# Order of the first loads in a two-layer diffusion trunk on eight cores: two weight blocks moved behind x, the position table moved between the halves of x

## The edit

GpSimd's memset of `KTp` moves ahead of its loads. Its queue then waits until the parameters `pk` have landed, issues the first four blocks (`ada` 0 to 3), waits until the second half of x has landed, and only then issues the other two that have no predecessor (Q and `ada` 4). In SyncE's queue the position table `ctab` (642 KB) moves from behind the second half of x to between the halves. Everything else stays.

```diff
         def load_free(q, e, upto):
 
             while load_free.n < len(order) and before[load_free.n] <= upto:
+                load_next(q, e, 1)
+
+        def load_next(q, e, count):
+
+            for _ in range(count):
                 i = load_free.n
                 pl, _, pname = order[i]
                 s, j = slot_of[i], before[i]
@@ sp_program
             for tb in range(2):
                 for kc in range(8):
                     e.dma_start(out=xT[:, kc, tb * 512:(tb + 1) * 512], in_=xT_d[kc * 128:(kc + 1) * 128, tb * 512:(tb + 1) * 512]).then_inc(*tick(f"ld_x0{tb}", kc, by=16))
-            e.dma_start(out=ctab[:], in_=ctab_d).then_inc(*tick("ld_tab", 0, by=16))
+                if tb == 0:
+                    e.dma_start(out=ctab[:], in_=ctab_d).then_inc(*tick("ld_tab", 0, by=16))
             e.dma_start(out=flags[:], in_=flags_d).then_inc(*tick("ld_c", "flags", by=16))
@@ pool_program
             e.dma_start(out=onesb[:], in_=cmat_d[4]).then_inc(*tick("ld_pool", "onesb", by=16))
+            e.memset(ap=bufs[0].ret.KTp[:], constant=0.0)
+            q.wait_ge(*at("ld_pk", 1))
+            load_next(q, e, 4)
+            q.wait_ge(*at("ld_x01", 7))
             load_free(q, e, -1)
@@
-                e.memset(ap=B.ret.KTp[:], constant=0.0)
-                if (l, g) == (0, 0):
+                if (l, g) != (0, 0):
+                    e.memset(ap=B.ret.KTp[:], constant=0.0)
+                else:
                     load_free(q, e, place[0, 0, ("ada", 3)])
                     pool_small(q, e)
                     q.wait_ge(*at("act_h", 0, 0, 1, 1, 7))
```

## What the kernel has to compute

```python
def trunk_layer(x, mod, states, p, pos):
    sh1, sc1, g1, sh2, sc2, g2 = jnp.split(mod[:, None, :].astype(x.dtype), 6, axis=-1)
    h = rmsnorm(x, p['norm1_g']) * (1.0 + sc1) + sh1
    mix, new_states = mixer(h, states, p, pos)      # proj = h @ w_in -> q, k, v, g, z, xbc, dt, xl, gl
    x = x + g1 * mix
    h = rmsnorm(x, p['norm2_g']) * (1.0 + sc2) + sh2
    x = x + g2 * conv_ffn(h, p)
    return x, new_states

# reference(), for each layer l
mod_ctx = (jax.nn.silu(c_ctx) @ w_ada[l] + b_ada[l])[None, :]
mod_lat = jax.nn.silu(c) @ w_ada[l] + b_ada[l]
```

## Baseline

| | before |
|---|---|
| time, median of 3 | 1939.09 us (1938.89 to 2007.47) |
| the profiled execution's own time | 1935.77 us |
| its span, slowest core | 1934.2 us |
| spans of the 8 cores | 1911.8 to 1934.2 us |
| TensorE busy | 1429.9 us (74%) |
| VectorE busy | 1232.6 us (64%) |
| ScalarE busy | 902.8 us (47%) |
| GpSimd busy | 381.3 us (20%) |
| bytes moved by DMA | 156.52 MB, mean 81 GB/s |

### Profiler output for the unedited kernel

How to read it: one execution, slowest core, us unless ns; L and a number is a source line. 1 busy time by engine, 2 the same in 40 slices (tenths; PEclk the granted TensorE clock), 3 DMA queues, 4 the chain that set the end, 5 groups by cost and what they waited for, 6 DMA issues and landing times.

```text
span 1934.2 us, 29908 instructions; the slowest of 8 cores (1911.8 to 1934.2 us)
## 1 busy us (share of the span) xinstructions
PE 1429.9 (74%) x10338; PEld 946.4 (49%) x10338; DVE 1232.6 (64%) x1902; ACT 902.8 (47%) x1518; POOL 381.3 (20%) x410
## 2 busy tenths in 40 slices
PE   0576754579998976468897684457899898646997
PEld 0244542338885444337744453233788544433773
DVE  0676487847995216657957657783799622665784
ACT  0633763445554136535553367344655413644552
POOL 2341006510000030430014300561000003042000
PEclk9987976989999988688999797698899999867999
DMA  9757201083314566049654520107322445104965
GB/s 153 175 102 133 51 6 42 1 137 71 62 35 78 95 112 115 17 72 171 113 105 82 108 52 6 42 1 126 72 55 53 75 81 96 17 17 64 171 112 161
DMA packets 49955, 156.52 MB, mean 81 GB/s; under 512 B 13840, under 2 KB 21904, under 8 KB 40592
## 3 DMA queue, kind: packets, MB, share of 16 engines
q0 software_dynamic: 27072, 130.65, 39.3%
q1 hardware_dynamic: 22736, 23.96, 3.9%
HBM read 271.83 MB, written 13.39 MB: 147 GB/s over the span
## 4 chain that ended last, share of the span: by engine, by line
PE 37%; DVE 25%; issue 17%; ACT 7%; POOL 5%; DMA 5%; SPq 2%; DVEq 1%; POOLq 0%; ACTq 0%
PE psd L864 12%; DVE uacc L1647 9%; DVE actT L1637 4%; PE psd L831 4%; DMA wbuf<-wpk 4%; PE psd L733 3%; PE psd L536 2%; PE psd L689 2%; SPq L433 2%; POOL X L1703 2%; PE psd L566 2%; PE psd L849 2%; DVE cacc L1417 2%; PE psd L641 1%; DVE As L1533 1%
## 5 line engine op out<-in xcount | busy, mean ns | idle before, releaser
L849 PE MATMUL psd<-h2T,wbuf 128*128 128x258 bf16 x4224 | 481.9, 275 | 47.2 <-DVE h2T L1386 46.6
L849 PEld LDWEIGHTS psd<-h2T,wbuf 128*128 128x128 bf16 x4224 | 410.1, 98 | 119.1 <-issue 56.8
L387 POOL DMA_DIRECT2D wbuf<-wpk x168 | 89.5, 537 | 1266.7 <-PE psd L849 514.4
L864 PE MATMUL psd<-actT,wbuf 128*128 128x512 bf16 x1056 | 239.1, 389 | 20.2 <-DVE uacc L1649 20.2
L1598 DVE SCALAR_TENSOR_TENSOR xT<-psd,modT,xT 128x512 f32<-128x512 f32 x96 | 72.1, 751 | 246.2 <-PE psd L864 162.9
L1649 DVE SCALAR_TENSOR_TENSOR uacc<-psd,pk,uacc 128x512 f32<-128x512 f32 x264 | 198.2, 751 | 28.8 <-DVE uacc L1647 1.8
L1229 ACT ACTIVATE uacc<-psd,pk 128x512 f32<-128x512 f32 x264 | 195.2, 767 | 44.1 <-PE psd L849 43.4
L1647 DVE SCALAR_TENSOR_TENSOR uacc<-psd,pk,uacc 128x512 f32<-128x512 f32 x264 | 196.5, 744 | 26.1 <-ACT uacc L1229 26.1
L864 PEld LDWEIGHTS psd<-actT,wbuf 128*128 128x128 bf16 x1056 | 105.4, 100 | 151.4 <-issue 32.5
L1217 ACT ACTIVATE uacc<-uacc 128x512 f32<-128x512 f32 x132 | 83.2, 630 | 192.1 <-DVE uacc L1649 192.1
L733 PE MATMUL psd<-X,cmat 128*128 128x384 f32 x192 | 91.4, 634 | 51.8 <-POOL X L1703 51.8
(11 more groups left out here) (217 smaller groups left out, 2112.7 us busy)
## 6 DMA issues: line engine op xcount, KB each, us to landing
wbuf<-wpk POOLq DMA_DIRECT2D x72, 1024.0 KB, 14.1
wbuf<-wpk POOLq DMA_DIRECT2D x32, 704.0 KB, 8.3
wbuf<-wpk POOLq DMA_DIRECT2D x24, 768.0 KB, 7.9
wbuf<-wpk POOLq DMA_DIRECT2D x32, 256.0 KB, 5.3
xT<-xT SPq DMA_DIRECT2D x24, 256.0 KB, 8.9
yT<-yo SPq DMA_DIRECT2D x24, 256.0 KB, 2.1
o_ssd<-Sst SPq DMA_DIRECT2D x24, 192.0 KB, 2.0
wbuf<-wpk POOLq DMA_DIRECT2D x8, 512.0 KB, 7.1
```

What stands on the lines that cost most here:

```text
L849: ins = e.matmul(out=pair(pd[u % 4])[:, s2, 0:258], lhsT=wv[:, kc, j * 128:(j + 1) * 128], rhs=B.h2T[:, kc, 2 * p + s2, :], start=(kc == 0 ...
L864: ins = e.matmul(out=ps[i % RING[l, g]][:, :], lhsT=wv[:, kc, :], rhs=B.actT[:, kc, tb * 512:(tb + 1) * 512], start=(kc == 0), stop=(kc == ...
```

## On the chip

The kernel needs nearly the same time, 0.42% less.

| | before | changed |
|---|---|---|
| median | 1940.34 us (6 runs) | 1930.47 us (6 runs, 1929.15 to 1934.72) |
| ratio of the times | | 0.9958, 95% interval 0.9943 to 0.9973 |
| the profiled execution's own time | 1935.77 us | 1934.72 us |
| its span, slowest core | 1934.2 us | 1933.2 us |
| mean of its eight spans | 1923.8 us | 1920.2 us |

The kernel is 0.42% faster, about 8 us; the interval allows 5 to 11 us. The profiled execution of the changed kernel is the slowest of its six, so its span alone shows too little.

A forecast was written before the change was run, and what follows sets the result against it. The prediction took the DMA engines as the bound: x's second half landing 9 to 12 us earlier, under 1 us from VectorE, less 1 to 2 us for held blocks, gives 9.5 us off 1939.1: 1929.5 us, range 1922.5 to 1936.5.

The forecast's parts named there:

- What the two blocks cost: DMA ahead of x: removing Q and `ada` 4, 1.84 MB at 164 GB/s times 0.959, saves about 10.7 us.
- The table ahead of the second half: DMA queue of x: `ctab`, 0.66 MB at 318 GB/s, put ahead of x's second half, costs 2.1 us.
- won on VectorE: Last 2.35 us wait before `hT`: the earlier table takes VectorE's work off it, under 1 us.
- The late start of the weights: Start of the kernel: four blocks start some 7 us later, x fills most of that time; 0 to 2 us net loss.
- the size of the shift: Landing of x's second half: 49 to 52 us instead of 61.5, that is 9 to 12 us earlier.
- where the loss came back: After x: the two held blocks share the engines with constants, rope tables and x's third part; 1 to 2 us taken off.
- The sum: Whole kernel: all terms together give 9.5 us off 1939.1 us.

## Looking back

### Why the prediction was right, and where a step missed

The prediction was 1929.5 us, 9.5 us less than before; the changed kernel took 1930.5 us. By the ratio 0.9958 that is 0.42%, about 8 us.

**The main cause.** Two weight blocks, that of the Q projection and one of the modulation (`ada` 4), no longer stand ahead of the second half of x. Put alone into the kernel before, that hold brought the second half of x from 58.8 to 47.3 us (mean of eight cores), the first activation that makes `hT` (the normalised x that the projections read) from 72.8 to 61.5 us, and the kernel to 1929.2 us (ratio 0.9912, interval 0.9871 to 0.9953). With everything else of the change kept and only the hold taken out, the half came at 62.0 us and the time was that of before (ratio 1.0015, interval 0.9974 to 1.0057).

**What the two blocks cost.** The prediction reckoned 10.7 us: 1.84 MB at the 164 GB/s of the casting queue (the queue of the weight loads), times its share of 0.959. Here it slipped, since 164 GB/s is already the rate at full share (4.41 MB in 28 us, by 0.959). Without the second factor it is 11.2 us. Measured: 11.5 us with the hold put alone into the kernel before, and 11.2 us between the changed kernel and the changed kernel without the hold, so 160 to 164 GB/s.
**Why x waited at all.** In the trace before, from 12 to 40 us, the two queues drained 647 and 648 packets, one for one, but a casting packet took 664 ns of an engine (95.9% of 16 engines over 28 us, by 647) and carried up to 8 KB, while the other queue spent its turns on the packets of a few bytes of the condition vector and on the parameters: 4.41 MB against 0.21 MB. The Trainium skill, page "DMA: Bandwidth & Descriptors", section "Queues, rings and completion order", says that each DMA engine goes round robin between the queues it has work for, a packet at a time; the 647 to 648 agree. With the weights held until the parameters were in, x used its turns from the start: 969 packets and 2.16 MB in the same stretch, 512 of them before 16 us and then 457 against 458 of the weights. That did not help its second half. The engines are full either way, and what counts is the work queued ahead of and beside the last transfer that compute waits for.

**The table ahead of the second half.** Predicted 2.1 us lost at the landing; measured 2.0 us, since with the table put back behind x the half came at 48.8 us instead of 50.8. Predicted under 1 us won on VectorE; measured 0.7 us: `hT` starts 13.3 us behind the landing with the early table and 14.0 us with the late one. Moving the table is a net loss of 1.3 us at `hT`, not a part of the gain.

**The late start of the weights.** Predicted 0 to 2 us; measured 1.4 us at the landing, with the wait for the parameters taken out. x fills the DMA engines only from about 8 us: in the changed kernel the share over the first 10 us is 0.52, and 0.70 without the wait.

**The step that missed: the size of the shift.** The prediction expected the second half at 49 to 52 us, which held (50.8), but called that 9 to 12 us earlier. It was 8.0 us earlier (11.5 less 2.0 less 1.4, within rounding), and 8.7 us at `hT`. The 61.5 us it started from belong to the slowest core alone, which was also the latest of all eight to get x; the mean core had the half at 58.8 us. After the change the eight cores lie within 1.1 us of each other (50.1 to 51.2 us), before it within 5 us. The difference of the prediction's own terms, 10.7 less 2.1 less 0 to 2, would have given 6.6 to 8.6 us.

**The second miss: where the loss came back.** The prediction took off 1 to 2 us for the held blocks, which would crowd the rope tables and come late for Q. Neither happened in the changed kernel: the rope tables landed at 54 us and were needed at 76 us, and the whole 8.7 us of `hT` are still there at the first K result. That crowding is real only with the table behind x, where they landed at 73 to 77 us and cost 0.4 us. What came back was 1.9 us at the V projection (8.7 us ahead at K, 6.9 us behind V), and the held blocks are not what took it: with the hold taken out of the changed kernel the way from K to V is as long (23.8 us, against 23.9 with it and 22.1 before). With the hold alone it is 23.0 us. That 1.9 us lie in the predicted 1 to 2 us is luck.

Two things are seen in the 1.9 us. One is that the V block took 14.3 us from issue to landing on the mean core, against 12.3 before, and TensorE waited for it up to 3.0 us on seven cores, against 2.5 and 2.2 us on two cores before. The other is the clock, as core 3 shows (start us, us, matmuls; the first line is of the K projection, the others of V):

```profile
98.60 1.46 PE L542 MATMUL psd<-wbuf,hT 128*128 128x384 bf16 x8
...
103.95 1.62 PE L542 MATMUL psd<-wbuf,hT 128*128 128x384 bf16 x8 [2.75 <-DMA wbuf<-wpk]
105.37 0.52 PE L527 MATMUL psd<-identb,Ktok 128*128 128x128 bf16 x3
105.69 2.76 PE L542 MATMUL psd<-wbuf,hT 128*128 128x384 bf16 x8
```

Eight matmuls take 1.46 us in the K projection, where the granted clock is 1.00, the level of 2.4 GHz. They take 2.76 us after the wait for V, where it is 0.50, the level of 1.2 GHz, from 106 to 108 us (mean of 100 to 110 us 0.83).

**Why the V block takes longer.** The third part of x is out of the question, since in the changed kernel it has landed by 83 us on every core and the V block is issued at 87 us or later. What goes with it is how close together the two cores of a neighbouring pair (0 and 1, 2 and 3, and so on) issue it. The table has the 24 pairs of the six traces, each core's time counted from its own start:

| issue of the V block, one core behind its neighbour | pairs | mean time to landing of the two |
|---|---|---|
| 0.0 to 0.8 us | 12 | 12.9 to 14.4 us, mean 13.9 |
| 1.0 to 1.9 us | 7 | 12.7 to 13.5 us, mean 13.1 |
| 2.2 to 4.1 us | 5 | 11.3 to 12.6 us, mean 11.9 |

In the kernel before two pairs are 3.4 and 4.1 us apart and take 11.3 and 11.4 us, the other two are 1.2 and 1.7 us apart and take 13.5 and 13.1 us. In the changed kernel all four are within 0.8 us and take 14.0 to 14.4 us. So a change that brings the cores into step may lose part of its gain by that. No run moves one core of a pair and nothing else, so the table shows what goes together and not that the one makes the other. It is also not the whole: with the table put back behind x the cores issue 1.3 to 2.8 us apart, and the way from K to V is still 0.6 us longer than before.

**The sum.** At the last V result the mean core is 6.9 us ahead, where the prediction had 9.5 us. From there the lead lasts. By the mean span of the cores, medians over executions, the changed kernel is 8.5 us shorter than before and the hold alone 12.0 us, after 6.9 and 10.2 us at V. That the time came within 1 us of the prediction is in part luck, as the interval of the ratio alone is 6 us wide.

### What to carry to other kernels

When the DMA engines are full, find the last transfer that compute waits for and take away what is queued ahead of it or beside it and is needed later; bringing earlier what was not last wins nothing (here the first half of x came 27 us earlier and the table 27 us earlier). Price a casting load by its source bytes. Take the baseline of a start-up wait from the mean of the cores, not from the slowest one, and price each part of a change by itself: here one part of three gave the gain and the other two took 2.6 us of it back at `hT`. Look at a wait on all cores before calling it new.

### What the runs showed of the hardware

The cores come in pairs of neighbours of which one is short and one long, in nearly every execution, and which of the two changes from run to run:

```profile
core 0: 1910.8 us, clock 0.876
core 1: 1932.0 us, clock 0.872
core 2: 1912.4 us, clock 0.877
core 3: 1933.2 us, clock 0.864
core 4: 1910.5 us, clock 0.878
core 5: 1927.6 us, clock 0.874
core 6: 1928.2 us, clock 0.867
core 7: 1907.0 us, clock 0.869
```

These are the spans and granted clocks of the changed kernel. In the trace before it was cores 1, 2, 4 and 7 that were long (1931.3 to 1934.2 us), the others 1911.8 to 1916.3 us. In each of these eight pairs the long core has the lower granted clock, by 0.002 to 0.013. That holds often but not always: in 25 executions of the kernel before, 94 of the 100 pairs differ by over 10 us, and the long core has the lower clock in 70 of them and the higher one in 18. In all 24 pairs of the six traces the core that issues its V block later than its neighbour, by as little as 0.02 us, is the long one at the end. The time of the kernel is that of the long partner. The Trainium skill, page "HBM Reference", section "Specifications (TRN2)", says that the two cores of a pair share the bandwidth of their memory. The pairs of these spans fit that, and so does the V block, which takes 13.9 us when both ask within 0.8 us of each other and 11.9 us when they are over 2 us apart; but no run here shows that it is the reason.

Second, the early first half of x changes what TensorE does and what clock it is granted. It sums the squares of that half at 26 to 30 us and then idles until 52 us. The stretches 30 to 80 us of the changed kernel, core 3 (busy time of PE first, then PEld, DVE, ACT, POOL; then granted clock, DMA share, GB/s):

```profile
30.00:40.00 10.00, 0.18 (x1) 0.00 (x0) 5.98 (x14) 0.00 (x0) 0.00 (x0) 0.67 1.00 182
40.00:50.00 10.00, 0.00 (x0) 0.00 (x0) 1.42 (x12) 0.00 (x0) 0.00 (x0) 0.50 0.98 251
50.00:60.00 10.00, 7.61 (x136) 4.45 (x136) 2.38 (x4) 8.53 (x18) 1.06 (x2) 0.50 0.98 148
60.00:70.00 10.00, 0.00 (x0) 0.00 (x0) 6.11 (x12) 8.23 (x13) 9.86 (x19) 0.50 1.01 167
70.00:80.00 10.00, 7.89 (x39) 3.99 (x40) 7.60 (x18) 6.30 (x10) 4.24 (x3) 0.78 1.09 248
```

In the kernel before, core 7 idled until 55 us and was granted 1.00 up to 120 us, while three other cores, with the same work, had 0.59 to 0.74 from 70 to 90 us; so the early matmuls are not the only thing that lowers the clock. It cost nothing here: the sums of the squares of the second half wait for ScalarE and take 4.22 us on either core, the first Q matmuls wait for ScalarE's `hT`, and the lead of 8.7 us at `hT` is unchanged at the first K result.
